# A decoder trunk on eight cores: a product moved to VectorE, small loads moved to GpSimd's queue, other places for casts and weight sums

**Profile.** The page is one execution under the profiler, slowest core; times in us unless marked ns, Lnnn a source line. Parts: engine busy times, 40 slices in busy tenths (PEclk is TensorE's granted clock), DMA queues, the critical chain, the costliest instruction groups (busy, mean ns, idle before and its releaser), DMA issues.

```text
span 2607.3 us, 42407 instructions; the slowest of 8 cores (2581.3 to 2607.3 us)
## 1 busy us (share of the span) xinstructions
PE 2484.6 (95%) x12512; PEld 1155.0 (44%) x12512; DVE 2024.8 (78%) x3417; ACT 1088.8 (42%) x1728; POOL 975.0 (37%) x1185
## 2 busy tenths in 40 slices
PE   4889999999999999999999999999999999999998
PEld 2344444444444444444444444444444444444443
DVE  3668877778787886787878888768777888777887
ACT  2335434344443543443444353434344454343323
POOL 3241524343444251442534334335144424243432
PEclk8999999999999999999999999999999999999999
DMA  9003627445323164452630334536352034374552
GB/s 216 18 6 53 100 54 124 74 73 90 56 54 57 18 113 75 81 91 48 118 65 17 58 66 75 97 52 117 64 97 41 17 57 82 49 124 79 105 129 83
DMA packets 59438, 195.19 MB, mean 75 GB/s; under 512 B 9808, under 2 KB 12624, under 8 KB 59216
## 3 DMA queue, kind: packets, MB, share of 16 engines
q0 software_dynamic: 46784, 164.78, 36.7%
q1 hardware_dynamic: 12432, 27.71, 3.6%
HBM read 348.83 MB, written 8.39 MB: 137 GB/s over the span
## 4 chain that ended last, share of the span: by engine, by line
PE 80%; DVE 8%; issue 5%; DMA 3%; ACT 1%; SPq 1%; DVEq 0%; POOL 0%; POOLq 0%; ACTq 0%
PE P L317 37%; PE P L361 23%; PE P L275 9%; PE P L312 7%; DMA W<-w_gu_t 2%; PE P L251 2%; DVE SM L598 1%; PE P L265 1%; DMA X<-x 1%; DVE VW L744 1%; DVE SM L603 1%; PE P L295 1%; DVE SM L601 1%; DVE VW L743 1%; DVE X L687 1%
## 5 line engine op out<-in xcount | busy, mean ns | idle before, releaser
L361 PE MATMUL P<-W,BIG 128*128 128x512 bf16 x2816 | 617.1, 379 | 0.0
L275 PE MATMUL P<-XT,W 128*128 128x512 bf16 x1792 | 418.1, 389 | 12.4 <-ACT XT L434 7.6
L361 PEld LDWEIGHTS P<-W,BIG 128*128 128x128 bf16 x2816 | 273.8, 98 | 322.6
L687 DVE SCALAR_TENSOR_TENSOR X<-X,P 128x512 f32<-128x512 f32 x384 | 258.2, 684 | 168.9 <-PE P L361 142.9
L317 PE MATMUL P<-TR,W 128*128 128x512 bf16 x1408 | 338.7, 384 | 29.0 <-DVE VR L756 29.0
L317 PE MATMUL P<-XT,VW 128*128 128x512 bf16 x1408 | 332.8, 380 | 0.3 <-DVE BIG L776 0.3
L317 PE MATMUL P<-XT,W 128*128 128x512 bf16 x1408 | 332.6, 379 | 0.3 <-DVE XT L730 0.3
L275 PEld LDWEIGHTS P<-XT,W 128*128 128x128 bf16 x1792 | 174.5, 100 | 223.9 <-issue 36.3
L479 ACT ACTIVATE SQ<-X,MV 128x1024 bf16<-128x1024 f32 x128 | 147.0, 1148 | 283.9 <-DVE MV L695 283.9
L497 ACT ACTIVATE VR<-P 128x512 f32<-128x512 f32 x176 | 104.8, 596 | 378.1 <-PE P L317 308.2
L982 POOL TENSOR_TENSOR MV<-MV,CNH 128x1 f32<-128x1 f32 x128 | 75.6, 591 | 447.1 <-DVE MV L701 447.1
(11 more groups left out here) (85 smaller groups left out, 3485.3 us busy)
## 6 DMA issues: line engine op xcount, KB each, us to landing
W<-w_gu_t POOLq DMA_DIRECT2D x176, 512.0 KB, 9.3
W<-w_dn_t POOLq DMA_DIRECT2D x88, 512.0 KB, 5.3
W<-w_chunks POOLq DMA_DIRECT2D x28, 512.0 KB, 8.6
X<-x SPq DMA_DIRECT2D x16, 512.0 KB, 15.3
W<-w_o_t POOLq DMA_DIRECT2D x16, 512.0 KB, 9.8
out<-X SPq DMA_DIRECT2D x16, 512.0 KB, 2.7
GBUF<-ln_g SPq DMA_DIRECT2D x8, 512.0 KB, 4.8
BBUF<-ln_b SPq DMA_DIRECT2D x8, 512.0 KB, 7.5
```

The lines of the kernel that those rows point to most:

```text
L275: r = e.matmul(o[:], lhsT=w[:, half, k, :], rhs=XT[:, k, n * 512:(n + 1) * 512], start=(k == 0), stop=(k == 7))
L361: r = e.matmul(o[:], lhsT=ACT_[:, k, i * 128:(i + 1) * 128], rhs=ws[k // 2][:, k % 2, nh * 512:(nh + 1) * 512], start=(k == 0), stop=(k == ...
L687: e.scalar_tensor_tensor(out=xs, in0=xs, scalar=alpha, in1=PS[where[("o", k)]][:], op0=ALU.mult, op1=ALU.add, accum_out=None if kn is None ...
```

**Starting point.**

| what | value |
|---|---|
| time, median of 3 | 2613.39 us |
| profiled execution: its time, its span | 2608.86 us, 2607.3 us (slowest core; cores 2581.3 to 2607.3) |
| busy share: PE, DVE, ACT, POOL | 95%, 78%, 42%, 37% |
| PE busy | 2484.6 us |
| chain of work that ended last: PE, DVE, issue, DMA | 80%, 8%, 5%, 3% |
| one group on PE: 28 matmuls of 0.217 us start to start (288 matmuls of L317 are 62.40 us of the chain) | 6.07 us |
| one group on DVE: mean busy of its operations (L756 0.689, L761 0.690, L766 0.689, L771 0.687, L743 0.892, L744 0.678, L750 0.686, L776 0.681) | 5.69 us |
| the same operations start to start, where none waits | 0.60 us each, L744 0.34 |
| GpSimd's product L993: 88 of 1354 ns and 88 of 1356 ns | 119.1 and 119.4 us |
| GpSimd's sum L990: 88 of 1445 ns and 88 of 1467 ns | 127.2 and 129.1 us |

**Computes.**

```python
for l in range(4):
    proj = x @ w_in[l]
    xa, gb, gc, p, uv = split(proj)
    ya = gb * causal_depthwise_conv3(gc * xa, w_conv[l])
    yb = trailing-window means (2, 4, 8, 16) of p, minus p, @ w_pool[l], * pool_scale[l]
    u, v = split(gelu(uv))
    yc = u * (tril(w_spatial[l]) mixes chunks of 128 positions of head_norm(v) * sgu_ln_g[l]  + b_spatial[l])
    h = layer_norm(ALPHA * x + concat(ya, yb, yc) @ w_o[l], ln1_g[l], ln1_b[l])
    g, u = split(h @ w_gate_up[l])
    x = layer_norm(ALPHA * h + (silu(g) * u) @ w_down[l], ln2_g[l], ln2_b[l])
```

**Modification.** The second silu reads `FV` and writes to the PSUM bank of product fy, ahead of GpSimd's sum instead of behind it; the product with it is VectorE's (`product_2`), and GpSimd keeps the one sum (`sum_22`). The parameter loads of the mixer, and the mask, move from SyncE's queue to GpSimd's; for layers 1 to 3 they are issued after the first slab's groups. In the first layer, casts, transposes and evictions of x tiles 4 to 15 come later in each stripe. The weight sums of group 14 move from group 12 to group 13, ahead of the products there, and those of group 15 to its end; in other groups their second part comes ahead of `sum_11`. The zero halos of a layer's first stripe are set first.

```diff
-                oy = bank(("fy", g), v_c12, g + 1)
+                oy = bank(("fy", g), v_o2, g + 1)
...
-                        e.wait_ge(g_o2, group(l, h, m0 + nk - 1) + 1)
+                        e.wait_ge(v_o2, group(l, h, m0 + nk - 1) + 1)
...
-                    if first:
-                        transposes(4 * n + 4)
...
-                        if first:
-                            transposes(4 * n + 5 + j)
+                        if first and j > 0:
+                            transposes(4 * n + 3 + j)
...
+                        if first and j < 2:
+                            transposes(4 * n + 6 + j)
...
-                    e.wait_ge(g_o2, g - 2 + 1)
+                    e.wait_ge(g_c22, g - 2 + 1)
                 e.activation(out=FV[g % 2], in_=PS[where[("fv", g)]][:], func=AF.Copy).then_inc(a_fv, 1)
 
             def copy_w(g):
                 e.wait_ge(m_fv2, g + 1)
+                if g >= 2:
+                    e.wait_ge(v_o2, g - 2 + 1)
                 e.activation(out=FW[g % 2], in_=PS[where[("fv", g)]][:], func=AF.Copy).then_inc(a_fw, 1)
...
             def silu_2(g):
-                e.wait_ge(g_c22, g + 1)
-                e.activation(out=FV[g % 2], in_=FV[g % 2], func=AF.Silu).then_inc(a_g2, 1)
+                e.wait_ge(v_c12, g + 1)
+                e.activation(out=PS[where[("fy", g)]][:], in_=FV[g % 2], func=AF.Silu).then_inc(a_g2, 1)
...
                             if m > m0:
                                 silu_1(g - 1)
-                                silu_2(g - 1)
                             copy_w(g)
+                            silu_2(g)
                         silu_1(g)
-                        silu_2(g)
...
+            def product_2(l, h, m):
+                g = group(l, h, m)
+                e.wait_ge(a_g2, g + 1)
+                e.wait_ge(g_c22, g + 1)
+                e.tensor_tensor(out=ACT_[:, m - 12 if m >= 12 else m, 512:1024], in0=PS[where[("fy", g)]][:], in1=FW[g % 2], op=ALU.mult).then_inc(v_o2, 1)
...
-                    if first:
-                        cast_in(4 * n + 4)
...
-                    if first:
-                        cast_in(4 * n + 5)
...
-                        e.wait_ge(d_par, 144 * (l + 1))
+                        e.wait_ge(d_par, 48 * (l + 1))
                     conv_taps(l, n, 0)
-                    if l == 0 and n == 0:
-                        spatial_weights(0)
+                    if first:
+                        cast_in(4 * n + 4)
                     conv_z(l, n, 1)
                     conv_out(l, n, 0)
                     if first:
-                        cast_in(4 * n + 6)
+                        cast_in(4 * n + 5)
                     conv_taps(l, n, 1)
                     conv_z(l, n, 2)
                     conv_out(l, n, 1)
                     if first:
-                        cast_in(4 * n + 7)
+                        cast_in(4 * n + 6)
+                    if l == 0 and n == 0:
+                        spatial_weights(0)
                     conv_taps(l, n, 2)
+                    if n == 0:
+                        e.wait_ge(d_bt, 96 * (l + 1))
                     spatial_bias(l, n, 0)
                     conv_out(l, n, 2)
+                    if first:
+                        cast_in(4 * n + 7)
                     spatial_gate(l, n, 0)
...
                             g = group(l, h, m)
                             sum_21(g)
                             sum_12(g)
-                            if m0 < m < m0 + nm - 2:
-                                weight_sums_1(l, h, m + 2)
+                            late = m0 + 1 if s == 1 else m0 - 1
+                            if m != late - 1 and m < m0 + nm - 2:
+                                weight_sums_1(l, h, m + 2 if m != late else m + 1)
                             if m > m0:
                                 product_1(l, h, m - 1)
+                                product_2(l, h, m - 1)
+                            if m != late - 1 and m < m0 + nm - 2:
+                                weight_sums_2(l, h, m + 2 if m != late else m + 1)
                             sum_11(g)
                             part_22(g)
-                            if m == m0:
+                            if m == late:
                                 weight_sums_1(l, h, m + 2)
-                            if m < m0 + nm - 2:
                                 weight_sums_2(l, h, m + 2)
                         product_1(l, h, m0 + nm - 1)
-                        if h == 0 and s == 0 and l + 1 < DEPTH:
+                        product_2(l, h, m0 + nm - 1)
+                        if h == 0 and s == 1 and l + 1 < DEPTH:
                             spatial_weights(l + 1)
...
+            def column_params(l):
+                p = l % 2
+                e.dma_start(out=GSG[p][:], in_=sgu_gT_d[l]).then_inc(d_par, 16)
+                e.dma_start(out=WC[p][:], in_=w_convT_d[l]).then_inc(d_par, 16)
+                e.dma_start(out=PSC[p][:], in_=pscale_d[l]).then_inc(d_par, 16)
+
+            def spatial_params(l):
+                for k in range(2):
+                    e.dma_start(out=SPARE[2 + k][:, 0:384].rearrange("p (h t) -> p h t", t=128), in_=w_spT_d[l][:, 3 * k:3 * k + 3, :]).then_inc(d_wsp, 16)
+                for j in range(3):
+                    for h in range(2):
+                        e.dma_start(out=BT[64 * h:64 * h + 64, j, :], in_=bass.AP(b_sp_h, l * 768 + (2 * j + h) * 128, [[0, 64], [1, 128]])).then_inc(d_bt, 16)
...
-            def gated(l, h, m):
-
-                g = group(l, h, m)
-                ml = m - 12 if m >= 12 else m
+            def sum_22(g):
                 e.wait_ge(v_t22, g + 1)
                 e.wait_ge(v_c12, g + 1)
                 e.tensor_tensor(out=FW[g % 2], in0=FV[g % 2], in1=FW[g % 2], op=ALU.subtract).then_inc(g_c22, 1)
-                e.wait_ge(a_g2, g + 1)
-                e.wait_ge(g_c22, g + 1)
-                e.tensor_tensor(out=ACT_[:, ml, 512:1024], in0=FV[g % 2], in1=FW[g % 2], op=ALU.mult).then_inc(g_o2, 1)
...
+            column_params(0)
             value_weights(0)
             loads_to(8)
+            e.dma_start(out=maskT[:], in_=c_maskT_d).then_inc(d_mask, 16)
+            spatial_params(0)
             e.wait_ge(g_init, 5)
             pool_weights(0)
...
                 for n in range(NG):
+                    if n == 0:
+                        halo(l, n, 0)
+                        halo(l, n, 1)
...
                         if t == 1:
-                            halo(l, n, 0)
-                            halo(l, n, 1)
                             if n == 0:
                                 loads_to(base + 8)
+                            else:
+                                halo(l, n, 0)
+                                halo(l, n, 1)
...
-                if l + 1 < DEPTH:
-                    pool_weights(l + 1)
...
-                            gated(l, h, m)
+                            sum_22(group(l, h, m))
...
+                            if h == 0 and l + 1 < DEPTH:
+                                pool_weights(l + 1)
+                                e.wait_ge(m_out, otile(l, 15, 1) + 1)
+                                column_params(l + 1)
+                                spatial_params(l + 1)
...
-            def mixer_params(l):
-                p = l % 2
...
             for i in range(NT):
                 e.dma_start(out=X[:, i, :], in_=x_d[i * 128:(i + 1) * 128, :]).then_inc(d_x[i], 16)
                 if i == 3:
-                    e.dma_start(out=maskT[:], in_=c_maskT_d).then_inc(d_const, 16)
                     e.dma_start(out=PINV[:], in_=c_pinv_d).then_inc(d_const, 16)
                     e.dma_start(out=PINVW[:], in_=c_pinvw_d).then_inc(d_const, 16)
                     e.dma_start(out=FLAG[:], in_=c_flag_d).then_inc(d_const, 16)
-                    mixer_params(0)
             norm_params(0, 0)
             for l in range(DEPTH):
-                if l + 1 < DEPTH:
-                    e.wait_ge(m_out, otile(l, 15, 1) + 1)
-                    mixer_params(l + 1)
```

More of the change, by code:

```diff
@@ L171, in build_program @@
         d_x = [sem(f"d_x{i}") for i in range(NT)]
-        d_id, d_const, d_par, d_wsp, d_gb, d_wp, d_out = (sem(n) for n in ("d_id", "d_const", "d_par", "d_wsp", "d_gb", "d_wp", "d_out"))
+        d_id, d_const, d_par, d_bt, d_mask, d_wsp, d_gb, d_wp, d_out = (sem(n) for n in ("d_id", "d_const", "d_par", "d_bt", "d_mask", "d_wsp", "d_gb", "d_wp", "d_out"))
         d_w = [sem(f"d_w{r}") for r in range(SLOTS)]
@@ L183, in build_program @@
         (v_id, v_cast0, v_sum, v_mean, v_m2, v_var, v_vn, v_pch, v_pd, v_z, v_y, v_conv, v_sga, v_sg, v_wmt, v_res, v_nm, v_ve, v_gam, v_beta,
-         v_wsum, v_bsum, v_c21, v_c12, v_c11, v_t22, v_wread, v_bread, v_o1) = (
+         v_wsum, v_bsum, v_c21, v_c12, v_c11, v_t22, v_wread, v_bread, v_o1, v_o2) = (
```

(24 more changed lines are left out.)

**Forecast.** TensorE was taken to bound the kernel, idle little more than 110 us, 85 of that in two waits. 2613 less 23 (start) and 15 (slab heads) gave 2575 us, 8 in 10 between 2553 and 2604.

**Effect.** The kernel now needs 0.87% less time.

The changed kernel took 2588.8 and 2591.66 us; its ratio to the kernel before is 0.9913, 95% interval [0.9891, 0.9936], which on 2613.39 us is 23 us less.

A forecast was written before the change was run, and what follows sets the result against it.

The forecast's parts named there:

- The start: First layer's start: x tile 4 issued some 20 us earlier takes 19 us off, later cast waits 4 of their 20 us.
- the weights share the DMA engines, so nothing more: At the start: no gain counted beyond the 19 us for x tile 4 and 4 us for eight later cast waits.
- Slab heads: Group 14's weight sum moves behind group 13's two sums: five heads gain 2.6 us each, 13 us, the others 2 us.
- the others 2 us: Slab heads other than the five with late weights: 2 us gained, beside 13 us at those five.
- the weights and two products: At slab heads, plain blocks of group 14 now wait for these: estimated 1.8 us where 3.55 stood.
- Inside slabs: Each of 176 groups: VectorE gets one more product of 0.68 us, near 5.2 us of a 6.07 us group; no cost counted.
- Blocking goes with GpSimd's product: Inside slabs: without that product, the cases where a weight sum takes 1.49 us in place of 0.42 go too.
- the strong way to the slower side: Inside slabs: VectorE's blocking remains, 58 groups lose 2.5 us, about 2720 us; slower by over 2% given 0.05.
- GpSimd was not on the path: Whole kernel: taking work off GpSimd gains nothing; its 239 us of products are worth nothing.

**Why the change gave less than forecast.**

The forecast was 2575 us, 38 us under the kernel before; the change gave 23, and 20.0 between the spans of the two profiled executions, which the stage times below add up to. (Each half of the feed-forward part has a first slab of 12 groups and a second of 10; there are eight of each. Stage times below are means over the cores where the slowest core is not named.) **The main cause of the measured time is that the moved start gave 8 us and not 23: as soon as TensorE no longer waited 19.3 us for x, it waited 32.1 us for the pool weights, four loads of 8 KB that stood last in GpSimd's queue.** With these four loads issued first and nothing else changed, the first output projection came another 17 to 19 us earlier and the kernel took 2568 to 2571 us in place of 2588 to 2592.

- *The start: 19 us for x tile 4, and 4 us for later casts, off; "the weights share the DMA engines, so nothing more".* This step failed at "nothing more". The wait did vanish, and all waits for casts up to 110 us fell from 44.3 to 13.3 us. But the DMA engines were 97 and 96% busy in the first 68 us of the two kernels, at 218 and 222 GB/s, so nearly the same bytes came in another order: by 47 us SyncE's queue had moved 4.9 MB in place of 3.2, and the last loads of GpSimd's queue, the pool weights, had landed only by 67.2 us. In the kernel before, the pool weights, issued from 7 us on, took 38 us and landed by 47, hidden by the stall on x that ended at 51; its trace showed this landing. TensorE's idle time up to the first output projection fell by 1.9 us only (58.0 to 56.1); the rest of the 8.0 is matmuls at a higher granted clock, once they ran. With the loads and casts moved alone, the wait for the pool weights was 29.7 us, so neither the product nor the weight sums have a part in it. The Trainium skill (DMA: Bandwidth & Descriptors, Queues, rings and completion order) says that each DMA engine takes turns between the queues that have work, and takes the descriptors of one queue's ring in their order; by that rule a small load waits for all that its queue holds ahead of it, and longer once another queue is busy too. The trace agrees: 8 to 11 us from issue to landing at the queue's front, 45 to 51 behind the weights.

- *Slab heads: five heads of the 3.55 us wait and its slow matmuls at 2.6 us each, the others 2 us; 15 together.* The mechanism held in part. The slowest core had four such heads and not five, all in second slabs of first halves, with waits of 3.3 to 3.6 us; three cores had none. In these slabs the slowest core gained 8.1 us. Where the wait was 1.26 us the matmuls ran at the full granted clock, but where the weights came later still TensorE again waited 3.29 us, with slow matmuls behind it (3.57 us for eight, that slab 67.6 us in place of 63.1). Two terms were mis-sized. First, the new wait for the weight sum of group 14, estimated at 1.8 us, is 1.3 us, but it stands in all eight second slabs, also in those that had had no wait because their weights came in time; second slabs of second halves became 5.7 us longer (61.7 to 63.1 us each). Second, "the others 2 us": the eight first slabs each had a wait of 1.8 us for `sum_21`, 14.6 us together, and with the weight sums put back these slabs took 12.3 us longer. All slabs together gave 9.3 us on the slowest core, in place of 15.

- *The new wait is that for "the weights and two products".* Right as a description, wrong as the limit. With the second weight sum placed ahead of both products, the wait for it fell from 10.1 to 2.1 us over the kernel, but another, for the first sum of group 15, rose from 1.8 to 11.3, and the time stayed (2588.0 us at best against 2587.9). VectorE has more work in groups 13 and 14 than TensorE leaves time for: three weight sums where there were two.

- *Inside slabs: one more product of VectorE for each group, no cost.* Nearly right. Loads and casts with the product on VectorE, against loads and casts alone: 5.5 us more in the first slabs and 1.1 less in the second slabs of second halves, a difference that the times (ratios 0.9961 and 0.9948) don't resolve. VectorE has 0.7 us left in a group, counted ahead of `sum_21`.

- *Blocking goes with GpSimd's product; the strong way to the slower side was that it stays.* It went for most groups: the first two operations of a weight sum, 0.892 and 0.678 us before, took 0.688 and 0.467. But GpSimd's product was not its only source. Of 43 long instances of the second operation in the kernel before, 10 ran beside GpSimd's sum, and 8 remain, one at each second slab's head, where it took 1.49 us. The Trainium skill (SBUF — State Buffer, SBUF: two separate sides) describes a pair of ports that VectorE, with two operands in SBUF, and GpSimd, reading SBUF, lock against each other for a whole instruction. The trace agrees: the operation that takes 0.42 us alone took 1.49 when it started 0.30 us after GpSimd's sum of 1.51 us began, and ended 0.28 us after it.

- *GpSimd was not on the path.* Right: it lost 251 us of busy time, and no stage of the ledger shows a gain beside the ones told.

What made the weights late in first halves of the kernel before was not part of the forecast and came out in a run: two loads of norm parameters, 1 MB together, issued just ahead of them (the first by 0.6 us). With these loads put off to group 17, and nothing else changed, the slabs there took 61.7 us on all cores in place of up to 68.1, and the kernel 0.9943 of the time before. The changed kernel lessens the effect on slow cores (63.1 to 67.6 us) and pays for it on all.

Left open: why the product on VectorE costs 0.6 to 0.95 us in each first slab (0.5 of it is a wait for `part_22` after the slab's start), and what made the mixers of later layers 0.8 us shorter each. With the loads, casts and earlier halos alone they gained about half of that; the rest came with the product, and no part was tried by itself. At the start, the moved loads and the later casts were not tried apart either.

**What to carry to other kernels.**

When the start of a kernel is bound by the bytes it loads, a wait for one load is removed only if the next needed load is also in time: list the landing of each, small ones too, against the moment it is first needed, and issue by need. A tiny load last in a full queue is as late as a large one. Before a stall is worked around in an engine's order, look at what else was issued just ahead of the late load; and where an engine is nearly full, a new order inside it moves the wait instead of ending it.

**What the hardware showed that was not expected.**

Four loads of 8 KB took 8.1 to 11.0 us from issue to landing at the front of GpSimd's queue and 45.4 to 50.6 us as the last of the 5.7 MB of that queue, while SyncE's queue moved 9.5 MB and the core's DMA engines were 96% busy.

A short wait of TensorE cost only itself, a long one more. In the kernel before, the granted clock stayed at 1.00 after the first wait of 1.83 us, with eight matmuls in 1.89 us. There it was 1.00 from 395 to 397 us and, after the wait of 3.55 us, 0.50 (the lower of the two levels, 1.2 GHz) from 401 to 404, with eight matmuls in 3.51 us:

```profile
401.00:404.00 3.00, 3.00 (x8) 1.07 (x9) 2.62 (x5) 0.00 (x0) 0.00 (x0) 0.50 1.09 172
```

(columns as in the page: busy us and instructions of PE, PEld, DVE, ACT and POOL, the granted clock, DMA's share, GB/s). After the wait of 1.26 us in the changed kernel it stayed at 1.00, with eight in 1.89 us; after one of 3.29 us it was 0.50. Between these the length alone does not tell: after one of 2.30 us it stayed at 1.00 on core 7, and after one of 2.26 us it was 0.52 on core 2.
